# A two-layer encoder trunk: six of the twelve turns of the residual stream moved from TensorE to VectorE

**Trace summary.** One profiled execution on the slowest core, in us unless ns is written; L12 is line 12 of the kernel. 1 busy time (PEld: TensorE's weight loads), 2 busy tenths in 40 slices (PEclk: granted clock), 3 DMA queues, 4 the chain that ended last, 5 costly groups with the idle time before them and its releaser, 6 DMA issues.

```text
span 1729.5 us, 21003 instructions
## 1 busy us (share of the span) xinstructions
PE 1719.5 (99%) x7828; PEld 1417.8 (82%) x7828; DVE 1067.8 (62%) x1343; ACT 806.1 (47%) x1062; POOL 58.2 (3%) x65
## 2 busy tenths in 40 slices
PE   9999999999999999999999999999999999999998
PEld 8888888888888888888777888888888888888887
DVE  7666666666666544555676656666666666654554
ACT  6544444444444434446665554444444444443443
POOL 1100000000000000002010100000000000000000
PEclk9999999999999999999999999999999999999999
DMA  8566566666655654555434556665566665565462
GB/s 293 184 195 193 193 192 191 191 190 192 191 193 176 210 194 170 204 193 186 147 122 154 187 189 192 191 191 192 191 192 193 194 193 193 207 207 189 176 213 104
DMA packets 163161, 326.36 MB, mean 189 GB/s; under 512 B 5668, under 2 KB 5796, under 8 KB 162856
## 3 DMA queue, kind: packets, MB, share of 16 engines
q1 hardware_dynamic: 162960, 324.67, 57.2%
q10 hardware_dynamic: 152, 1.06, 0.2%
HBM read 323.61 MB, written 2.10 MB: 188 GB/s over the span
## 4 chain that ended last, share of the span: by engine, by line
PE 97%; DMA 1%; DVE 1%; ACT 0%; SPq 0%; issue 0%; DVEq 0%
PE acc L1015 32%; PE acc L1017 32%; PE acc L1016 32%; DMA raw<-pool_w_in 1%; PE acc L1035 1%; PE acc L1164 1%; PE acc L1192 1%; PE acc L1179 0%; PE acc L1143 0%; ACT prob L496 0%; SPq L266 0%; DVE hblk L972 0%; DVE hsq L975 0%; DVE ysc L688 0%; PE acc L1050 0%
## 5 line engine op out<-in xcount | busy, mean ns | idle before, releaser
L644 DVE TENSOR_TENSOR w_lo<-raw,w_hi 128x1024 fp32r<-128x1024 f32 x584 | 703.0, 1208 | 563.3 <-ACT w_hi L342 560.1
L342 ACT ACTIVATE w_hi<-raw 128x1024 fp32r<-128x1024 f32 x584 | 604.7, 1037 | 788.5 <-PE acc L1017 784.7
L1015 PE MATMUL acc<-w_hi,xT_hi 128*128 128x512 f32 x1568 | 613.0, 391 | 0.0
L1017 PE MATMUL acc<-w_hi,xT_lo 128*128 128x512 f32 x1568 | 610.3, 389 | 0.0
L1016 PE MATMUL acc<-w_lo,xT_hi 128*128 128x512 f32 x1568 | 610.2, 389 | 0.0
L1015 PEld LDWEIGHTS acc<-w_hi,xT_hi 128*128 128x128 f32 x1568 | 294.4, 188 | 63.1 <-issue 1.5
L1017 PEld LDWEIGHTS acc<-w_hi,xT_lo 128*128 128x128 f32 x1568 | 294.3, 188 | 61.4
L1016 PEld LDWEIGHTS acc<-w_lo,xT_hi 128*128 128x128 f32 x1568 | 294.4, 188 | 60.0
L1015 PE MATMUL acc<-w_hi,hT_hi 128*128 128x512 f32 x858 | 335.9, 391 | 0.0
L1017 PE MATMUL acc<-w_hi,hT_lo 128*128 128x512 f32 x858 | 334.0, 389 | 0.0
L1016 PE MATMUL acc<-w_lo,hT_hi 128*128 128x512 f32 x858 | 334.0, 389 | 0.0
(11 more groups left out here) (115 smaller groups left out, 428.8 us busy)
## 6 DMA issues: line engine op xcount, KB each, us to landing
raw<-w_gate_in SPq DMA_DIRECT2D x88, 1024.0 KB, 5.1
raw<-w_up_in SPq DMA_DIRECT2D x88, 1024.0 KB, 5.1
raw<-w_down_in SPq DMA_DIRECT2D x64, 1024.0 KB, 5.0
raw<-w_down_in SPq DMA_DIRECT2D x32, 768.0 KB, 4.3
raw<-w_q_in SPq DMA_DIRECT2D x16, 1024.0 KB, 5.0
raw<-w_o_in SPq DMA_DIRECT2D x16, 1024.0 KB, 5.0
raw<-w_kv_in SPq DMA_DIRECT2D x4, 1024.0 KB, 5.3
raw<-pool_w_in SPq DMA_DIRECT2D x3, 1024.0 KB, 12.9
```

Source lines behind the costliest of these rows:

```text
L342: nc.scalar.activation(w_hi[:, i % RING, 0:tiles * C], slot, ACT.Copy).then_inc(hi_ready, 1)
L644: nc.vector.tensor_tensor(w_lo[:, i % RING, 0:tiles * C], slot, w_hi[:, i % RING, 0:tiles * C].bitcast(F32), ALU.subtract).then_inc(unit_r ...
L1015: nc.tensor.matmul(dst, at_hi[:, k, tok], w_hi[:, w, cols], start=first and kk == 0, stop=False)
L1017: last = nc.tensor.matmul(dst, at_lo[:, k, tok], w_hi[:, w, cols], start=False, stop=end)
```

**Timings so far.**

| | before |
|---|---|
| median time, 3 runs | 1731.26 us (1731.1 to 1732.46) |
| time of the profiled execution | 1731.26 us |
| its span | 1729.5 us |
| TensorE matmul busy | 1719.5 us, 99% |
| VectorE busy | 1067.8 us, 62% |
| ScalarE busy | 806.1 us, 47% |
| share of TensorE in the chain that ended last | 97% |
| waits of TensorE, all together | 2.9 us |
| VectorE busy in 600 to 660 us (first down) | 29.35 us of 60 |
| VectorE busy in 960 to 1000 us (output projection) | 24.86 us of 40 |
| granted clock | 1.00 in both stretches |

**Reference program.**

```
h = h + pool_mix(rmsnorm(h, pool_norm))                      # layer 0
h = h + (silu(xn @ w_gate0) * (xn @ w_up0)) @ w_down0        # xn = rmsnorm(h, ffn_norm0)
kv = rmsnorm(h, kv_norm) @ w_kv
q  = rmsnorm(h, attn_norm) @ w_q                             # layer 1
h = h + attention(q, kv, sinks) @ w_o
h = h + (silu(xn @ w_gate1) * (xn @ w_up1)) @ w_down1        # xn = rmsnorm(h, ffn_norm1)
out = rmsnorm(h, final_norm)
# SEQ 256, D_MODEL 2048, D_FF 5632, all float32
```

**Change tried.** In the first down projection and in the output projection, blocks 0 to 2 of `hblk` are now turned by VectorE: `h_turn` writes 32x32 block transposes to `xT_f`, an f32 view of the bytes of `xT_lo`. ScalarE's `x_hi_part` rounds from there into `xT_hi`, and VectorE's `x_lo_part` then forms `xT_lo` in place. Block 3 of each is turned by TensorE as before. Three semaphores (`xt_full`, `xt_hi`, `xt_lo`) order the new steps, and the loops of ScalarE and VectorE over the blocks of the first down are unrolled.

```diff
...
-FILL_K = 8
-FILL_G = 9
-HI_G = 8
+FILL_K = 5
+FILL_G = 6
+HI_G = 5
 FILL_Q = 5
-FILL_O, HI_O = FILL_G + GROUPS * FILL_Q, 16
+FILL_O, HI_O = FILL_G + GROUPS * FILL_Q, 13
+TURNED = 3
...
+        xT_f = at("xT_f", [P, KD, S], F32, o_xlo)
...
+            def x_hi_part(l, c, gain=None):
+
+                ac.wait_ge(xt_full, TURNED * l + c + 1)
+                if gain is None:
+                    last = nc.scalar.activation(xT_hi[:, 4 * c:4 * c + 4, :], xT_f[:, 4 * c:4 * c + 4, :], ACT.Copy)
+                else:
+                    for k in range(4 * c, 4 * c + 4):
+                        last = nc.scalar.activation(xT_hi[:, k, :], xT_f[:, k, :], ACT.Copy,
+                                                    scale=gains[:, gain, k:k + 1])
+                last.then_inc(xt_hi, 1)
...
+                    if not first and l == 0 and i == 8:
+                        x_hi_part(0, b - 1)
                     if not first and i == 5:
-                        if l == 0:
-                            turn_hi(FILL_DOWN + b - 1, xT_hi, 4 * b - 4)
...
-                        turn_hi(FILL_O + c, xT_hi, 4 * c, G_FFN1)
                         squares(JOB_O + c, c, BLK_O + c)
+                    c = {(2, 5): 0, (3, 1): 1, (3, 7): 2}.get((b, i))
+                    if c is not None:
+                        x_hi_part(1, c, G_FFN1)
...
+            def h_turn(l, c, pbs):
+
+                for pb in pbs:
+                    src = hblk[pb * QUAD:(pb + 1) * QUAD, :, :].rearrange("r t (k q c) -> r t k q c", k=4, q=4)
+                    for q in range(4):
+                        dst = xT_f[q * QUAD:(q + 1) * QUAD, 4 * c:4 * c + 4, :].rearrange(
+                            "c k (t b r) -> c t k b r", t=T, b=4)
+                        last = nc.vector.transpose(dst[:, :, :, pb, :], src[:, :, :, q, :])
+                    if pb == 3:
+                        last.then_inc(xt_full, 1)
+
+            def x_lo_part(l, c, gain=None):
+                ve.wait_ge(xt_hi, TURNED * l + c + 1)
+                if gain is None:
+                    last = nc.vector.tensor_tensor(xT_lo[:, 4 * c:4 * c + 4, :], xT_f[:, 4 * c:4 * c + 4, :],
+                                                   xT_hi[:, 4 * c:4 * c + 4, :].bitcast(F32), ALU.subtract)
+                else:
+                    for k in range(4 * c, 4 * c + 4):
+                        last = lo_of(xT_lo, xT_hi, xT_f[:, k, :], gain, k)
+                last.then_inc(xt_lo, 1)
...
+                    if first and l == 1 and i == 0:
+                        x_lo_part(1, 2, G_FFN1)
...
-                                     FILL_DOWN + b - 2 if l == 0 else None)
-                    if not first and i == 5 and l == 0:
-                        turn_lo(HI_DOWN + b - 1, xT_lo, xT_hi, 4 * b - 4)
+                        residual_out(pair, b - 1, 8 * lap, BLK_DOWN[l] + b - 1, None,
+                                     b - 1 if l == 0 else 0)
+                        if l == 0:
+                            ve.wait_ge(job_out, JOB_DOWN[0] + b)
+                    if not first and 3 <= i < 7 and l == 0:
+                        h_turn(0, b - 1, [i - 3])
+                    if not first and i == 9 and l == 0:
+                        x_lo_part(0, b - 1)
 
             for j in range(NFB):
                 gate_up(0, j, j == 0)
-            down(0, 0, True)
-            with ve.Fori(1, NBLK) as b:
-                down(0, b, False)
+            for b in range(NBLK):
+                down(0, b, b == 0)
...
-                    c = {(2, 3): 0, (2, 6): 1, (3, 5): 2}.get((b, i))
+                    c = {(2, 6): 0, (3, 2): 1}.get((b, i))
                     if c is not None:
-                        turn_lo(HI_O + c, xT_lo, xT_hi, 4 * c, G_FFN1)
+                        x_lo_part(1, c, G_FFN1)
                     if b == 2 and i == 0:
-                        residual_out(JOB_O % 2, 0, 8 * LAP_O + 14, BLK_O, FILL_DOWN + 3)
-                    if b == 2 and i == 3:
-                        residual_out((JOB_O + 1) % 2, 1, 8 * LAP_O + 16, BLK_O + 1, FILL_O)
+                        residual_out(JOB_O % 2, 0, 8 * LAP_O + 14, BLK_O, FILL_DOWN)
+                        ve.wait_ge(job_out, JOB_O + 1)
+                    if b == 2 and i == 4:
+                        residual_out((JOB_O + 1) % 2, 1, 8 * LAP_O + 16, BLK_O + 1, None, TURNED + 1)
+                        ve.wait_ge(job_out, JOB_O + 2)
                     if b == 3 and i == 2:
-                        residual_out((JOB_O + 2) % 2, 2, 8 * (LAP_O + 3), BLK_O + 2, FILL_O + 1)
+                        residual_out((JOB_O + 2) % 2, 2, 8 * (LAP_O + 3), BLK_O + 2, None, TURNED + 2)
+                        ve.wait_ge(job_out, JOB_O + 3)
+                    if b == 2:
+                        h_turn(1, i // 4, [i % 4])
+                    if b == 3 and 3 <= i < 7:
+                        h_turn(1, 2, [i - 3])
...
-                    if u == 2 and not first and l == 0:
-                        te.wait_ge(job_out, job)
-                        turn(hblk, FILL_DOWN + b - 1)
...
-                if u % 2 == 0:
-                    te.wait_ge(t_free[1], FILL_DOWN + u // 2 + 1)
+                if u % 2 == 0 and u // 2 < TURNED:
+                    te.wait_ge(xt_lo, u // 2 + 1)
+                elif u % 2 == 0:
+                    te.wait_ge(t_free[1], FILL_DOWN + 1)
...
-                    c = {(2, 0): 0, (2, 3): 1, (3, 2): 2}.get((b, u))
-                    if c is not None:
-                        te.wait_ge(job_out, JOB_O + c + 1)
-                        turn(hblk, FILL_O + c)
...
```

More of the change, by code:

```diff
@@ L210, in trunk @@
         t_free = [sem(f"t_free{b}") for b in range(2)]
+        xt_full = sem("xt_full")
+        xt_hi = sem("xt_hi")
+        xt_lo = sem("xt_lo")
         at_full = sem("at_full")
@@ L453, in gate_up @@
                     if first and l == 1 and i == 5:
-                        turn_hi(FILL_O + 3, xT_hi, 12, G_FFN1)
+                        turn_hi(FILL_O, xT_hi, 12, G_FFN1)
                         squares(JOB_O + 3, 3, BLK_O + 3)
@@ L479, in _ @@
                 gate_up(0, j, False)
-            down(0, 0, True)
-            with ac.Fori(1, NBLK) as b:
-                down(0, b, False)
+            for b in range(NBLK):
+                down(0, b, b == 0)
             def exps(item):
@@ L563, in _ @@
                 if i == 5:
-                    turn_hi(FILL_DOWN + 3, xT_hi, 12)
+                    turn_hi(FILL_DOWN, xT_hi, 12)
                     squares(JOB_DOWN[0] + 3, 3, BLK_DOWN[0] + 3)
@@ L694, in pool_out, with hblk_free, residual_out @@
                 last.then_inc(job_out, 1)
-            def hblk_free(blk, fill):
+            def hblk_free(blk, fill=None, turned=0):
                 if fill is not None:
                     ve.wait_ge(t_full[1], fill + 1)
+                if turned > 0:
+                    ve.wait_ge(xt_full, turned)
                 ve.wait_ge(sq_done, 2 * blk)
                 ve.wait_ge(h_stored, blk)
-            def residual_out(pair, c, used, blk, fill):
+            def h_turn(l, c, pbs):
[16 more added lines that the diff above has]
+                last.then_inc(xt_lo, 1)
+            def residual_out(pair, c, used, blk, fill=None, turned=0):
                 ve.wait_ge(unit_used, used)
-                hblk_free(blk, fill)
+                hblk_free(blk, fill, turned)
                 for t in range(T):
@@ L798, in gate_up @@
                         if i == 2:
-                            residual_out((JOB_O + 3) % 2, 3, 8 * LAP_GU[1], BLK_O + 3, FILL_O + 2)
+                            residual_out((JOB_O + 3) % 2, 3, 8 * LAP_GU[1], BLK_O + 3, None, 2 * TURNED)
                         if i == 5:
-                            turn_lo(HI_O + 3, xT_lo, xT_hi, 12, G_FFN1)
+                            turn_lo(HI_O, xT_lo, xT_hi, 12, G_FFN1)
                     if first and i == 6:
@@ L825, in down @@
                         pair = (JOB_DOWN[l] + b - 1) % 2
-                        residual_out(pair, b - 1, 8 * lap, BLK_DOWN[l] + b - 1,
-                                     FILL_DOWN + b - 2 if l == 0 else None)
-                    if not first and i == 5 and l == 0:
-                        turn_lo(HI_DOWN + b - 1, xT_lo, xT_hi, 4 * b - 4)
+                        residual_out(pair, b - 1, 8 * lap, BLK_DOWN[l] + b - 1, None,
[6 more added lines that the diff above has]
+                        x_lo_part(0, b - 1)
             for j in range(NFB):
                 gate_up(0, j, j == 0)
-            down(0, 0, True)
-            with ve.Fori(1, NBLK) as b:
-                down(0, b, False)
+            for b in range(NBLK):
+                down(0, b, b == 0)
             def row_stats(item):
@@ L913, in _ @@
                 if i == 2:
-                    residual_out((JOB_DOWN[0] + 3) % 2, 3, 8 * LAP_KV, BLK_DOWN[0] + 3, FILL_DOWN + 2)
+                    residual_out((JOB_DOWN[0] + 3) % 2, 3, 8 * LAP_KV, BLK_DOWN[0] + 3, None, TURNED)
                 if i == 5:
```

(15 more changed lines are left out.)

**Forecast.** The prediction took TensorE to bound the kernel where the change acts: 5.3 us saved by six turns, 1.6 to 1.8 given back in waits for VectorE, 3.6 net, so 1727.6 us, expected within 1725.8 to 1730.6.

**Effect.** The kernel needs nearly the same time, 0.22% less.

| | before | changed |
|---|---|---|
| median time, 20 runs each | 1731.11 us | 1727.59 us (1727.36 to 1728.94) |
| ratio, 95% interval | | 0.9978 (0.9972 to 0.9985) |
| time of the profiled execution | 1731.26 us | 1727.63 us |
| its span | 1729.5 us | 1725.9 us |

The kernel is 3.5 us faster, 0.22%. The page of the changed kernel: busy times and instructions, then the chain that ended last, then one costly group.

The account below looks back on a forecast made before the run.

Parts of the forecast that it names:

- TensorE bounds the stretches, so what leaves its queue shortens the kernel: Where the change acts: TensorE, 97% of the chain that ended last, bounds; work leaving its queue shortens the kernel, unless VectorE lags.
- Eight transposes cost 0.89 us: TensorE's queue: each turn's eight transposes cost about 0.89 us; six turns go, which gives back 5.3 us.
- No wait in the first down: First down: VectorE needs 3.05 us a unit against TensorE's 2.72 for four units of 24; no cost expected.
- VectorE comes 1.2 us late with the seventh weight unit behind the output projection's first residual, and 1.6 us in all with the eighth: Output projection: seventh unit ready after 25.7 us, due after 24.5; eighth 28.8 against 27.2; TensorE waits about 1.6 us.
- VectorE catches up in the last block: Output projection's last block: two units are free of transposes and VectorE catches up, with little room.
- The way to end slower: transposes drawn out by GpSimd's copy of the same block: Output projection: four block transposes take say 2.4 us, TensorE waits some 9 us, kernel 1735 us; slower had chance 0.07.

**Why the prediction was right, and where it was off.**

The cause of the 3.5 us is the time that six turns took in TensorE's queue, about 5.5 us, less the 1.75 us that TensorE now loses waiting for VectorE in the output projection. That makes 3.7 us in the two stretches of the traces that hold the turned blocks (from the first activation turn to the first residual of the output projection, and from there to TensorE's last turn); the spans differ by 3.6 us and the medians by 3.5. When the eight transposes of each of the six turns were put back as idle work, with everything else of the change left in, the kernel took 1731.32 us, as before (1731.34 us in the same session). The forecast was 1727.6 us; measured were 1727.59 us.

**TensorE bounds the stretches, so what leaves its queue shortens the kernel.** Right. With only the first down changed, the kernel took 1728.56 us, 2.8 us less for three turns.

**Eight transposes cost 0.89 us.** Somewhat small for the first down. The stretch that holds it shrank by 2.79 us, 0.93 us a turn. The estimate took the distance from the last matmul ahead of the turn to the second behind it, 1.34 us, less two slots, and left out that the next matmuls also stood up to 0.24 us apart instead of 0.227, as in the kernel before:

```profile
594.22 0.40 PE L1017 MATMUL acc<-w_hi,hT_lo 128*128 128x512 f32 x1
594.46 0.40 PE L1015 MATMUL acc<-w_hi,hT_hi 128*128 128x512 f32 x1
594.69 0.39 PE L1016 MATMUL acc<-w_lo,hT_hi 128*128 128x512 f32 x1
```

In the output projection, with the low parts of VectorE moved out of the way, the stretch fell from 59.65 to 57.17 us and still held 0.2 us of waiting, so three turns were worth 2.7 us, 0.9 each.

**No wait in the first down.** Right. VectorE has the same 3.05 us cycle there (its weight differences start at 590.48, 593.53 and 596.59 us), against a unit of 2.72 us of TensorE, but for four units in a row only. With the first down changed alone, TensorE waited for no weight unit.

**VectorE comes 1.2 us late with the seventh weight unit behind the output projection's first residual, and 1.6 us in all with the eighth.** Right in place and mechanism. The seventh was ready 25.5 us after the start of the residual and was asked for after 24.3 us (forecast 25.7 and 24.5). With VectorE's low parts made later, nothing else changed, the stretch of the output projection took 57.17 us instead of 58.73, the kernel 1726.12 us, and no wait on `w_lo` was listed any more. Slightly small in size: TensorE lost about 1.75 us, where the units were late by 1.2 and then 1.5 us in all. The term counted only how late the units were (the sum allowed 1.6 to 1.8 us for it), and each restart cost some 0.25 us more than the recorded idle time. The turns were worth 5.5 us and not 5.3, so both terms were a little small, with opposite signs, and nearly cancelled. That the total met the measured time to 0.01 us is luck: the terms, and the step from the traces to the medians, are good to 0.1 or 0.2 us each.

**VectorE catches up in the last block.** Right that TensorE doesn't wait again: its list has no third wait. Three units of that block are free of transposes, and not two as forecast. It was closer than the list shows. Behind them VectorE falls back again: its fifth to eighth unit there are ready 1.4, 1.1, 0.8 and 0.4 us before TensorE starts them (the last at 996.32 us for 996.72).

**The way to end slower: transposes drawn out by GpSimd's copy of the same block.** It didn't happen. GpSimd copied the block from 950.35 to 951.39 us, beside the first four transposes, and they took 1.78 us, as the activation turns in gate and up did.

What the timings alone don't settle: with only the output projection changed, the kernel took 1730.33 us with an interval of the ratio from 0.9985 to 1.0003. That this part gains is shown by the trace (58.74 against 59.65 us in its stretch) and not by the runs. The gain from making the low parts later rests on the traces in the same way. Each kernel has one trace, but the stretches repeat: in kernels whose code for a stretch is the same, its length agrees within 0.01 us where the turns are gone (853.41 us three times, 58.73 and 58.74), and where TensorE has them, or idle ones in their place, within 0.08 us (856.12 to 856.20, 59.65 to 59.68).

The Trainium skill, page "VectorE: DVE Perf Modes", section "The three transpose paths", gives 390 ns for a 128x128 bf16 transpose on TensorE and 311 ns on VectorE, the latter in 32x32 blocks only. By these figures VectorE would be the quicker one. In this float32 kernel the order in engine time is the other way round: a turned block of 256x512, eight such squares, takes VectorE 16 x 0.436 = 7.0 us and TensorE 0.9 us of its queue. The measurement decides, and the move still paid, because VectorE was idle for 38% of the span and TensorE was not.

**What to carry to other kernels.**

Where one engine bounds a stretch without a gap, work taken out of its queue is worth what it adds to the distance between the starts of its neighbours, however much longer another engine needs for it, as long as that engine keeps up. Check keeping up by a deadline sum over the densest stretch (ready times against due times, unit by unit, starting from how many units are in hand), not by its share of busy time: VectorE had 64% over the span and was late all the same. And what isn't urgent should stand behind such a stretch: the same instructions in another order were worth 1.56 us of the stretch here, over 40% of what the whole change gained.

**What the runs showed of the hardware.**

- A short wait of TensorE costs more than its idle record. Idle of 1.09 us went with 1.36 us lost between the starts of the matmuls, and 0.16 us with 0.41 us; the first matmul after the wait is recorded with 0.47 to 0.50 us instead of 0.39, and the second starts 0.31 to 0.34 us after it.
- Behind a turn the first matmuls look the same (0.48 us, then 0.32 us to the next start). With 1.04 us for eight and 0.27 us for the last, the transposes themselves start 0.11 us apart, and eight times that is already the turn's 0.9 us. The Trainium skill, page "TensorE: Matmul & The Clock Gate", section "Back-to-back issue gap", states 81 ns for a matmul of 128 columns in a stream with weight loads and 56 ns for an isolated one; the float32 transposes of this trace are slower than both.
- The granted clock stayed at 1.00 of full speed, the 2.4 GHz level, from 950 to 1015 us in the changed kernel: waits of 1.1 and 0.2 us did not lower it.
